# mLSTM gate rows: from matmul broadcasts to transfers and a GpSimd mask, with the exponentials and the output units reordered

## What was changed

The negated running-maximum rows go from SBUF to a DRAM tensor and from there, in one GpSimd transfer of 1 MB, to all partitions, into the space of the attention's turned queries and keys (`xh`), so it waits for the last attention scores. GpSimd then masks them with four `affine_select` of 512 columns each. ScalarE takes the exponential of the masked row with the column term as bias, four instructions a head instead of two. VectorE's `args` goes. The scores have two banks and the weights two buffers. The exponentials of head 0 stand before ScalarE's evacuation of the values (`mvo_tile(0)`), one output unit stands between the values of two heads, and each of the four cells is turned and split by itself, with its output unit behind it. The weight units' parts are placed elsewhere between the heads.

```diff
 # PE, per head
-                for d in range(2):
-                    mm = pe.matmul(m_bc[:, d, :], ident[0:8, d * H + h:d * H + h + 1].broadcast_to([8, P]),
-                                   g_neg_rows[d], start=True, stop=True)
 # PE, order
-            m_pair(0)
-            for t in range(NT):
-                out_unit(t, 0)
-            for h in range(1, H):
-                m_pair(h)
-                m_out(h - 1)
-                out_unit(0, h)
-            out_unit(1, 1)
-            turn_cells(0)
-            turn_cells(1).then_inc(S["mg_turned"], 1)
-            m_out(H - 1)
-            out_unit(1, 2)
-            turn_cells(2).then_inc(S["mg_turned"], 1)
-            out_unit(0, 4)
-            out_unit(0, 5)
-            turn_cells(3).then_inc(S["mg_turned"], 1)
-            out_unit(0, 6)
-            out_unit(0, 7).then_inc(S["acc_done0"], 1)
+            m_scores(0)
+            m_scores(1)
+            out_unit(0, 0)
+            m_out(0)
+            m_scores(2)
+            out_unit(1, 0)
+            m_out(1)
+            m_scores(3)
+            out_unit(0, 1)
+            m_out(2)
+            out_unit(1, 1)
+            turn_cells(0)
+            out_unit(0, 2)
+            m_out(3)
+            out_unit(1, 2)
+            turn_cells(1)
+            out_unit(0, 3)
+            late_unit(0)
+            late_unit(1)
+            turn_cells(2)
+            late_unit(2)
+            turn_cells(3)
+            late_unit(3).then_inc(S["acc_done0"], 1)
 # (late_unit(h) waits for the low part of cell h, then out_unit(0, 4 + h))
 # ACT
-            hi_upto(act, b + 36)
+            hi_upto(act, b + 34)
+            exps(0)
...
+                for d in range(2):
+                    for j in range(NT):
+                        c0, c1, p0 = m_cols(d, j)
+                        row = m_bc[:, d, h, :] if c1 - c0 == T else m_diag[:, d, h, :]
+                        act.activation(m_w[:, h % 2, d, p0:p0 + c1 - c0], row, ACT.Exp,
+                                       bias=g_cols[:, 0, d, j, d * H + h:d * H + h + 1]).then_inc(S["m_exp"], 1)
 # ACT, the end of the stage
+            merged_hi(1)
+            squares(3)
+            hi_upto(act, b + 37)
+            merged_hi(2)
+            hi_upto(act, b + 38)
+            merged_hi(3)
             hi_upto(act, b + 40)
             hi_upto(act, b + 41)
             act_norm_sq(act, s, 0)
 # DVE, the end of the stage
-            merged_rest(4, slice(6, 7))
-            gated_cells(H - 1)
-            lo_upto(dve, base + 39)
-            merged_rest(5, slice(7, 8))
+            merged_rest(2)
+            gated_cells(3)
+            lo_upto(dve, base + 37)
+            merged_rest(3)
+            lo_upto(dve, base + 39)
             lo_upto(dve, base + 40)
             dve_norm_start(dve, s, 0)
 # POOL
+            pool.wait_ge(S["g_scan"], at("g_scan", L, 8))
+            for d in range(2):
+                pool.dma_start(neg_dram[d * H:(d + 1) * H, :], g_neg_rows[d][d * H:(d + 1) * H, :])\
+                    .then_inc(S["neg_out"], 16)
+            pool.wait_ge(S["neg_out"], at("neg_out", L))
+            pool.wait_ge(S["a_scores"], at("a_scores", L))
+            pool.dma_start(m_bc.rearrange("p d h t -> p (d h t)"),
+                           neg_dram.rearrange("r t -> (r t)").partition_broadcast(P)).then_inc(S["bc_in"], 16)
...
+                pool.affine_select(o, m_bc[:, d, :, i * P:(i + 1) * P], [[0, H], [sign, P]], ALU.is_ge, -1e30, base=0,
+                                   channel_multiplier=-sign).then_inc(S["m_masked"], 1)
```

More of the change, by code:

```diff
@@ L88 @@
     margins=3, mixrows2=32, wg_in=16, wg_hi=1, wg_lo=1,
[L89 to L92, removed]
+    aqk0_done=1, aqk_out=2, rot=12, a_turned=2, a_t_out=4, av_out=2, srow_out=2,
+    gates=2, gates_out=1, gates_turned=1, g_biased=2, g_min=2, g_exp=1, g_ln=1, g_logf=1, g_turned=1, g_rows=1,
+    g_scan=10, neg_out=32, bc_in=16, g_cols_turned=1, g_cols=1, g_em=3,
+    xp_out=4, conv_first=8, conv=32, conv_silu=1, mv0_done=1, mo_out=4, mo_gain=1,
     a_scores=8, a_masked=16, a_exp=16, a_p_turned=8, a_p_out=8, a_o=8, a_rden=1, a_out=1,
-    m_scores=4, m_arg=16, m_exp=8, m_p=16, m_num=8, m_den=16, m_rden=4, m_fwd=8, m_cell=8,
+    m_scores=4, m_masked=4, m_exp=16, m_p=16, m_num=8, m_den=8, m_rden=4, m_fwd=8, m_cell=8,
     m_ss=8, m_var=4, m_rstd=4, m_out=8,
-    mg_turned=4, m_hi=5, m_lo=5,
+    mg_turned=5, m_hi=6, m_lo=6,
 )
@@ L163, in build @@
         at_mask = const[:, 896:896 + 512].rearrange("p (i j) -> p i j", i=NT)
[L164 to L167, removed]
+        cos = const[:, 1408:1424].rearrange("p (i r) -> p i r", i=NT)
+        sin = const[:, 1424:1440].rearrange("p (i r) -> p i r", i=NT)
         t_rows = r[:, :, :].rearrange("p a b -> p (a b)")[:, 0:256].rearrange("p (a b) -> p a b", a=2)
@@ L219, in build @@
         gm = part(1024).rearrange("p (i v) -> p i v", i=NT)
-        m_e = hidden_flat[:, 0:768].rearrange("p (d n) -> p d n", d=2)
         m_wp = part(4 * 384)
-        m_w = m_wp[:, 0:768].rearrange("p (d n) -> p d n", d=2)
-        m_pt = m_wp[:, 768:1536].rearrange("p (d n) -> p d n", d=2)
+        m_w = m_wp.rearrange("p (b d n) -> p b d n", b=2, d=2)
         a_p = m_wp[:, 0:1024].rearrange("p (b i j) -> p b i j", b=2, i=NT)
@@ L233, in build @@
         a_out = xp.rearrange("p k t -> p (k t)")[:, 0:1024].rearrange("p (i v) -> p i v", i=NT)
-        rot_t = m_e.rearrange("p d n -> p (d n)")
-        rot_u = m_w.rearrange("p d n -> p (d n)")
+        rot_t = hidden_flat[:, 0:512]
+        rot_u = m_wp[:, 0:512]
         g_i = few(NT * 8).rearrange("p (i r) -> p i r", i=NT)
@@ L240, in build @@
         g_cols = few(NT * 2 * 2 * 8).rearrange("p (m d i r) -> p m d i r", m=2, d=2, i=NT)
-        g_em = few(2 * NT * 8).rearrange("p (d i r) -> p d i r", d=2, i=NT)
+        g_em = few(2 * NT * H).rearrange("p (d i h) -> p d i h", d=2, i=NT)
         a_mx = few(16).rearrange("p (h i) -> p h i", h=AH)
@@ L1278, in sp_mix2 @@
                 load(sp, b + 28 + k, w_cols(wo, 0, 1024, k, 1))
+        m_diag = hidden_flat[:, :].rearrange("p (d h t) -> p d h t", d=2, h=H)
+        neg_dram = nc.dram_tensor("neg_rows", (2 * H, T), F32, kind="Internal").ap()
         g_bank = bank[:, 2, T:T + 2 * NG].rearrange("p (i g) -> p i g", i=NT)
-        m_s = bank[:, 4, :].rearrange("p (s t) -> p s t", s=NT)
-        m_bc = bank[:, 5, :].rearrange("p (d t) -> p d t", d=2)
+        m_s2 = bank[:, 4:6, :].rearrange("p b (s t) -> p b s t", s=NT)
+        m_bc = xh[:, :, :].rearrange("p i d -> p (i d)").rearrange("p (d h t) -> p d h t", d=2, h=H)
         merged = bank[:, 4:6, :].rearrange("p b (k t) -> p (b k) t", k=2)
@@ L1326, in pe_mix2 @@
                                start=True, stop=True)
-            mm.then_inc(S["srow"], 1)
+            mm.then_inc(S["gates"], 1)
             def av_unit(k):
@@ L1446, in pe_mix2, with m_scores @@
                     mm.then_inc(S["mg_turned"], 1)
-            def m_pair(h):
+            def m_scores(h):
                 if h == 0:
@@ L1452, in m_pair @@
                     pe.wait_ge(S["conv_silu"], at("conv_silu", L))
-                else:
-                    pe_hold(pe, S["m_p"], at("m_p", L, 4 * h))
+                if h >= 2:
+                    pe.wait_ge(S["m_p"], at("m_p", L, 4 * (h - 1)))
                 for j in range(NT):
-                    pe.matmul(m_s[:, j, :], conv_y[:, 4 + h, j * P:(j + 1) * P], conv_y[:, h, :],
-                              start=True, stop=True)
-                for d in range(2):
-                    mm = pe.matmul(m_bc[:, d, :], ident[0:8, d * H + h:d * H + h + 1].broadcast_to([8, P]),
-                                   g_neg_rows[d], start=True, stop=True)
+                    mm = pe.matmul(m_s2[:, h % 2, j, :], conv_y[:, 4 + h, j * P:(j + 1) * P], conv_y[:, h, :],
+                                   start=True, stop=True)
                 mm.then_inc(S["m_scores"], 1)
@@ L1475, in m_out @@
                             c0, c1, p0 = m_cols(d, j)
-                            lhs = m_pt[:, d, p0 + i * P - c0:p0 + (i + 1) * P - c0]
+                            lhs = m_w[:, h % 2, d, p0 + i * P - c0:p0 + (i + 1) * P - c0]
                             mm = pe.matmul(o, lhs, va[:, j, h, :], start=j == of[0], stop=j == of[-1])
@@ L1483, in turn_cells, with late_unit @@
             def turn_cells(h):
+                pe.wait_ge(S["m_out"], at("m_out", L, 2 * h + 2))
+                pe.wait_ge(S["m_p"], at("m_p", L, 12 if h < 2 else 16))
+                if h % 2:
+                    pe.wait_ge(S["m_lo"], at("m_lo", L, 2 + h))
                 for i in range(NT):
                     mm = pe.transpose(merged[:, h, i * P:(i + 1) * P], cell[:, i, h * P:(h + 1) * P], ident)
-                return mm
-            m_pair(0)
-            pe.wait_ge(S["m_lo"], at("m_lo", L, 2))
-            for t in range(NT):
-                out_unit(t, 0)
-            for h in range(1, H):
-                m_pair(h)
-                m_out(h - 1)
```

(162 more changed lines are left out.)

## The program it belongs to

```python
def mlstm_direction(q, k, v, i_pre, f_pre):       # h heads, s tokens; run forward and on flipped input
    log_f = log_sigmoid(f_pre)
    # chunked in the reference; over the whole sequence it is:
    cum = cumsum(log_f)                            # over tokens
    decay = cum[:, None] - cum[None, :] + i_pre[None, :]     # [t, s], only s <= t
    m_t = max(decay, over s)
    qk = (q @ k.T) * exp(decay - m_t)
    num, den = qk @ v, qk.sum(-1)
    return num / maximum(abs(den), exp(-m_t))

cell = h_fwd + h_bwd
cell = cell * rsqrt(mean(cell * cell) + NORM_EPS)
mlstm_out = sigmoid(mo) * (cell * mlstm_norm_gain)
return concatenate([attn_out, mlstm_out]) @ w_out
```

## Baseline

| what | before |
|---|---|
| median of three runs | 2156.84 us |
| profiled execution's own time | 2156.89 us |
| its span | 2154.8 us |
| PE busy | 2140.1 us (99%) |
| DVE busy | 1314.2 us (61%) |
| ACT busy | 1070.8 us (50%) |
| POOL busy | 65.5 us (3%) |
| granted TensorE clock | 0.999 |
| PE share of the chain that ended last | 96% |
| mean DMA throughput | 183 GB/s |
| low part of one weight unit, DVE L291 | 1224 ns, 711 times |
| a transfer of a 512 KB broadcast of rows by GpSimd in the mLSTM, to landing | 4.9 us |
| ScalarE's evacuation of values, tile 0, L1597: start | 1400.98 us |
| its first scores matmul of the mLSTM, PE L1456: start | 1404.35 us |

### Profiler output for the unedited kernel

The page is one execution under the profiler, slowest core; times in us unless marked ns, Lnnn a source line. Parts: engine busy times, 40 slices in busy tenths (PEclk is TensorE's granted clock), DMA queues, the critical chain, the costliest instruction groups (busy, mean ns, idle before and its releaser), DMA issues.

```text
span 2154.8 us, 27856 instructions
## 1 busy us (share of the span) xinstructions
PE 2140.1 (99%) x10882; PEld 1805.6 (84%) x10882; DVE 1314.2 (61%) x1828; ACT 1070.8 (50%) x1540; POOL 65.5 (3%) x107
## 2 busy tenths in 40 slices
PE   8999999999999999999999999999999999999998
PEld 7888999888888899988888888878888888878887
DVE  5556766555655677665565556785556556577554
ACT  5444554444544455454454446564445445665443
POOL 0000010000000001000000000010000000001000
PEclk9999999999999999999999999999999999999999
DMA  7766754666666584566656666337666665644663
GB/s 240 239 188 182 210 181 140 215 186 189 201 186 189 172 231 141 196 196 189 188 179 208 187 184 183 116 118 224 186 189 201 188 186 168 179 133 147 188 187 98
DMA packets 313942, 393.65 MB, mean 183 GB/s; under 512 B 17828, under 2 KB 272052, under 8 KB 313812
## 3 DMA queue, kind: packets, MB, share of 16 engines
q1 hardware_dynamic: 309120, 375.52, 57.8%
q0 software_dynamic: 4528, 16.29, 2.4%
q10 hardware_dynamic: 164, 0.06, 0.0%
HBM read 390.75 MB, written 1.05 MB: 182 GB/s over the span
## 4 chain that ended last, share of the span: by engine, by line
PE 96%; DVE 2%; issue 1%; DMA 0%; ACT 0%; SPq 0%; POOL 0%; DVEq 0%; POOLq 0%
PE bank L307 26%; PE bank L309 26%; PE bank L308 26%; PE bank L301 4%; PE bank L302 4%; PE bank L303 4%; PE bank L433 2%; PE bank L446 1%; PE bank L1382 1%; DVE w_lo L291 1%; PE bank L1403 1%; PE bank L916 1%; DVE hidden L1804 0%; PE bank L1392 0%; PE bank L1477 0%
## 5 line engine op out<-in xcount | busy, mean ns | idle before, releaser
L291 DVE TENSOR_TENSOR w_lo<-stage,w_hi 128x1024 fp32r<-128x1024 f32 x711 | 865.2, 1224 | 644.9 <-ACT w_hi L284 643.9
L284 ACT ACTIVATE w_hi<-stage 128x1024 fp32r<-128x1024 f32 x711 | 746.3, 1058 | 711.1 <-PE bank L309 575.1
L307 PE MATMUL bank<-w_hi,xt_hi 128*128 128x512 f32 x1760 | 699.4, 397 | 0.4 <-DVE xt_lo L760 0.2
L309 PE MATMUL bank<-w_hi,xt_lo 128*128 128x512 f32 x1760 | 687.1, 390 | 0.0
L308 PE MATMUL bank<-w_lo,xt_hi 128*128 128x512 f32 x1760 | 686.0, 390 | 0.0
L309 PEld LDWEIGHTS bank<-w_hi,xt_lo 128*128 128x128 f32 x1760 | 330.6, 188 | 70.8
L307 PEld LDWEIGHTS bank<-w_hi,xt_hi 128*128 128x128 f32 x1760 | 330.9, 188 | 68.5 <-issue 3.1
L308 PEld LDWEIGHTS bank<-w_lo,xt_hi 128*128 128x128 f32 x1760 | 331.2, 188 | 64.4
L307 PE MATMUL bank<-w_hi,mt_hi 128*128 128x512 f32 x768 | 303.3, 395 | 0.0
L309 PE MATMUL bank<-w_hi,mt_lo 128*128 128x512 f32 x768 | 299.8, 390 | 0.0
L308 PE MATMUL bank<-w_lo,mt_hi 128*128 128x512 f32 x768 | 299.0, 389 | 0.0
(11 more groups left out here) (263 smaller groups left out, 1411.0 us busy)
## 6 DMA issues: line engine op xcount, KB each, us to landing
stage<-in_ffn_w SPq DMA_DIRECT2D x352, 256.0 KB, 3.3
stage<-in_ffn_w_in SPq DMA_DIRECT2D x352, 256.0 KB, 3.3
stage<-in_ffn_w SPq DMA_DIRECT2D x88, 512.0 KB, 3.6
stage<-in_ffn_w_out SPq DMA_DIRECT2D x88, 512.0 KB, 3.7
stage<-in_w_in SPq DMA_DIRECT2D x80, 512.0 KB, 4.5
stage<-in_mix_w_in SPq DMA_DIRECT2D x56, 512.0 KB, 4.0
stage<-in_w_out SPq DMA_DIRECT2D x16, 512.0 KB, 4.3
stage<-in_mix_w_out SPq DMA_DIRECT2D x16, 512.0 KB, 3.3
```

Source lines behind the costliest of these rows:

```text
L284: act.activation(w_hi[:, u % RING, :], stage[:, u % STAGED, :], ACT.Copy).then_inc(S["hi_ready"], 1)
L291: dve.tensor_tensor(w_lo[:, u % RING, :], stage[:, u % STAGED, :], f32(w_hi[:, u % RING, :]), ALU.subtract).then_inc(S["lo_ready"], 1)
L307: pe.matmul(o, m_hi, hi, start=first, stop=False)
L309: return pe.matmul(o, m_lo, hi, start=False, stop=last)
```

## Measured

Change in run time: -0.21%.

The changed kernel takes 2152.51 us (median of 14 runs, 2152.16 to 2154.10) against 2157.13 us for the kernel before (14 runs, 2156.11 to 2157.95): 4.6 us less, ratio 0.9979 with a 95% interval of 0.9973 to 0.9986. That is faster by a small amount that lies outside the interval. The forecast was no change.

A forecast was written before the change was run, and what follows sets the result against it. TensorE, 99% busy, was taken to bound the kernel: -8.4 + 3.5 + 4 + 2 = +1.1 us, with 0.6 us of vanishing small waits given back, made 2157.3 us, range 2151.5 to 2162.5.

The forecast's parts named there:

- about 9.5 us of new waits: TensorE, both layers: 3.5 us at the cells' end, 4 us for the norm, 2 us from late masks.
- 0.6 us of old ones: TensorE between heads: small waits that vanish, giving 0.6 us back.
- The work that leaves TensorE between the heads: Between the heads: a head's two gate broadcasts hold TensorE 1.05 us; eight pairs removed, 8.4 us.
- The masking: VectorE's masking goes too, but its idle time hardly reached TensorE; no gain was counted.
- The waits behind the last turns: Cells' end: each turn of cells 2 and 3 exposes its split, 0.9 us twice a layer, 3.5 us in all.
- The wait for the norm: Stage end: three low parts start the norm some 2 us late; TensorE waits about 2 us a layer, 4 us.
- TensorE had just enough units to fill: From norm to turn, 1435.24 to 1440.48: no spare TensorE units, so it waits about 2 us a layer.
- The masks: GpSimd's four 512-column masks finish between 1398 and 1403, delaying values' evacuation and TensorE 1 us a layer, 2 us in all.
- The rival that I named: Masks in time, norm's delay absorbed by TensorE's queue; only 3.5 us of costs stay: about 2152 us; chance of faster 0.25.

## Review

### Why the prediction missed, and where it was right

The prediction said that TensorE work of 8.4 us goes and that about 9.5 us of new waits come, less 0.6 us of old ones: 2157.3 us, no change. Measured were 2152.51 us, 4.6 us faster than the 2157.13 us of before. The range held it, the direction did not.

**Main cause.** The time comes from the gate broadcasts that left TensorE, the 8-row matmuls that copied two gate rows a head to all partitions, and it comes through because VectorE lost work, its masking above all, at the same time. In the kernel before both engines were nearly full between two heads: with 5.3 us between two of VectorE's maskings it was idle for 0.5 us. With the broadcasts of three heads left out of the kernel before it took 2156.17 us instead of 2157.20; with the maskings of three heads left out, 2156.68 us instead of 2157.43; with both left out, 2150.49 us instead of 2157.43. With two 8-row matmuls a head put back into the changed kernel it took 2165.87 us. The change removes both kinds of work for all eight heads and then gives back about 6 us at the end of the stage. That both must lose work was shown in the kernel before, in its order.

**The work that leaves TensorE between the heads was the first mis-sized term.** A pair of broadcasts was read as 1.05 us, from the start of the first to the start of the next unit, 8.4 us for eight; with 0.6 us of small waits that makes 9.0 us. By the distances between starts 11.0 us went in the two layers: 8.4 us of broadcasts, 2.3 us of scores (4.06 to 2.90 us in the first layer), 1.1 us of short waits and 0.3 us of values, less 1.1 us that the output units take more. Part of the scores' share belongs to the broadcasts, which lengthen their neighbours: with the broadcasts of three heads left out of the kernel before and its order kept, a pair gave 1.25 us. The rest came with the new order, and no run tells it apart.

**The masking was dismissed for the wrong reason.** The prediction gave VectorE's masking no price, because VectorE's idle time hardly reached TensorE. That both kinds of work leave at once spared its sum; this was luck. Its statement that TensorE bounds the kernel would have promised over 6 us for leaving out the broadcasts of three heads in both layers, and the run showed 1.0 us less and 5.9 us of waits for VectorE. That TensorE did not wait meant that VectorE just kept up, not that it had room.

**The waits behind the last turns were right.** Expected were 0.9 us four times; the trace lists 3.7 us in four waits. Counted by starts, a turn with its wait takes 1.31 us where one without takes 0.13; against the kernel before the turns cost 4.3 us more in the two layers, 0.8 us above the forecast 3.5.

**The wait for the norm was the second mis-sized term, and here a step failed.** The direction was right: three low parts (3.48 us) stand before the norm, and TensorE waits for it. I took 2 us a layer, 4 us in all; it was 0.97 us in the first layer and 2.0 us in both. Two things were off. The norm starts 1.8 us behind the unit that frees its input (TensorE goes on to its next unit at 1431.42, the norm starts at 1433.19), but it started 0.2 us behind it before (1435.04 and 1435.24), so it was delayed by 1.6 us. And the step "TensorE had just enough units to fill" failed: I took the 5.24 us from the norm to the turn as the length of the norm's chain, but the turn's start was TensorE's own arrival. The half of the normed tile that the turn needs was ready about 0.7 us sooner, at about 1439.7 (an estimate: half of VectorE's 1.29 us for the two halves after 1439.09), while TensorE came at 1440.48. A delay of 1.6 us less 0.7 us of slack leaves 0.9 us. With one weight unit's parts moved ahead in the changed kernel, so that two and not three stand before the norm, this wait went from 1.9 to 0.2 us in the list of waits, and the kernel took 2150.17 us, 2.3 us less.

**The masks were the third mis-sized term.** I let a 512-column mask cost up to four times a 128-column one and took 2 us of delay. It costs 0.63 to 0.67 us against 0.57 us, all four were done 2.6 us before they were wanted in the first layer and 1.2 us before in the second, and this term is zero.

So three terms were mis-sized by about 2 us each, all on the same side; less the 0.8 us more at the turns, that is the difference of about 5 us between the forecast of +0.5 us and the measured -4.6 us. The rival that I named, masks in time and the norm's delay absorbed, at 2152 us, came close to what was measured, in part by luck: half of the norm's delay did reach TensorE (2.0 us), and the 2 us that left TensorE beyond the forecast made up for it.

The Trainium skill, "Perfetto Trace Analysis", section "Optimization Strategy", advises to find, within a regime, the gaps on the engine that one optimizes for and what blocks it there. The trace agrees in part: between the heads TensorE's list of waits has 0.5 us, all for VectorE, but its size says nothing of how close VectorE was, and it took the run without the broadcasts to show that.

What stays open: the changed order, the second bank for the scores and the second buffer for the weights came together with the rest, and the kernel after was not run with VectorE's masking kept or with the old order. So it is not shown how much of VectorE's relief is the masking and how much the low parts of weights that moved away from between the heads. What the transfer to all partitions and the exponentials' place ahead of the values' evacuation are worth by themselves was not tried either. The trace shows neither delaying TensorE, since the first scores start right behind the unit before them, at 1404.10.

### What to carry to other kernels

Where one engine looks 99% busy, take one round of the loop and count each other engine's idle time in it. Engines that hand work to each other have the same period anyway; the one with little idle time in it (here VectorE, 0.5 us of 5.3) bounds too. Work taken from one of them beyond that turns into waits, and the gain comes from relieving both. Before saying that a delayed chain costs its full delay, find when its first needed piece was ready and not when the waiting engine used it; the difference is slack. When work is reordered to fill gaps in the middle, look at the tail, where conversions that were pushed back and turns with nothing behind them collect; here moving one unit's parts forward brought another 2.3 us, half as much as the 4.6 us of the whole change.

### What the runs showed of the hardware

- GpSimd's affine_select of 128x512 float32 took 0.63 to 0.67 us, of 128x128 0.57 us: four times the columns cost 0.1 us or less.
- One GpSimd transfer of 8 rows of 256 float32 from DRAM to all 128 partitions (1 MB) landed after 6.7 us (median of two).
- A float32 matmul with 8 rows and 256 columns was not cheaper on TensorE than one with 128 rows: 0.53 us from start to start, against 0.34 to 0.52 us for the scores' 128-row ones, by their neighbours.
- Two 8-row matmuls cost a head 1.54 us when each stood alone between 128-row ones, and 1.25 us side by side, their longer neighbours included.
- ScalarE's exponentials, which follow the silu, take a table load (1.28 us at 1398.64 in the kernel after). The Trainium skill, "ScalarE: Activation LUTs", section "What ACT_TABLE_LOAD costs", gives about 1283 ns for the load, and the trace agrees. It adds a drain of about 1380 ns for every switch to another set; here the trace differs, with no such gap beside the load: the exponential starts 1.30 us after the load's start, and the instruction before ended 0.02 us ahead of it.
